# A hybrid decoder layer on eight cores: where the residual of the mixing part is normalised

### Which function is being tuned?

```python
def _layernorm(x, g, b):
    mu = jnp.mean(xf, axis=-1, keepdims=True)
    var = jnp.mean(jnp.square(xf - mu), axis=-1, keepdims=True)
    return (xf - mu) * lax.rsqrt(var + LN_EPS) * g + b

# mixing part: windowed attention A and dilated attention B, gated and projected
m = sigmoid(ga) * (oa @ w_br_a) + sigmoid(gb) * (ob @ w_br_b)
mix = m @ w_o
# post layer
h = _layernorm(ALPHA * x + mix, ln1_g, ln1_b)
u, v = jnp.split(h @ w_up, 2, axis=-1)
a = sum((conv_w[j] * ext[:, j:j + t] for j in range(CONV_W)), conv_b)
f = (gelu(a) * v) @ w_down
y = _layernorm(ALPHA * h + f, ln2_g, ln2_b)
```

### What does the change do?

The mixing part no longer makes the normalised f32 rows. It stores the un-normalised sum, straight from the x buffer, as `h_scr`, and keeps scale and bias of each row in a small tile `rn` that outlives the part. The x buffers are six instead of four, the three `hh` buffers and the gamma and beta rows of the first LayerNorm are gone from the part; a new load into an x buffer waits for the normalisation and for the store from it. `ffn` loads gamma and beta behind the up projection into the buffers of two weight slices, and before a block's residual is added, ScalarE applies scale and bias in place (`norm_h`) and GpSimd multiplies and adds.

```diff
...
+        K.rn = sb("rn", [128, 34], F32)
...
-    lnb = A.alloc([2, D], F32)
-    xs4 = [A.alloc([1, D], F32) for _ in range(4)]
+    xs4 = [A.alloc([1, D], F32) for _ in range(6)]
...
-    hh = [A.alloc([1, D], F32) for _ in range(3)]
...
-                    if q >= 4:
-                        sp.wait_ge(a_hn, 2 * (q - 3))
-                    sp.dma_start(out=xs4[q % 4][0:n, 0, :], in_=xrows(s0, n)).then_inc(d_xs[q % 4], 16)
-
-            for i in range(2):
-                sp.dma_start(out=lnb[:, i, :], in_=I["ln"][i:i + 1, :].partition_broadcast(128)).then_inc(d_lnb, 16)
+                    if q >= NX:
+                        sp.wait_ge(a_hn, q - NX + 1)
+                        sp.wait_ge(d_zs[q % NX], 16 * (q // NX))
+                    sp.dma_start(out=xs4[q % NX][0:n, 0, :], in_=xrows(s0, n)).then_inc(d_xs[q % NX], 16)
...
-                    t_ = hh[q % 3][0:n, 0, :]
-                    pool.wait_ge(a_hn, 2 * (q + 1))
-                    pool.tensor_tensor(out=t_, in0=t_, in1=lnb[0:n, 0, :], op=MUL).then_inc(o_h, 1)
-                    pool.wait_ge(o_h, 2 * q + 1)
-                    pool.tensor_tensor(out=t_, in0=t_, in1=lnb[0:n, 1, :], op=ADD).then_inc(o_h, 1)
-                    pool.wait_ge(o_h, 2 * q + 2)
-                    pool.dma_start(out=h_scr[s0:s0 + n, :], in_=t_).then_inc(d_hh[q % 3], 16)
-            for s in range(3):
-                pool.wait_ge(d_hh[s], 16 * len(range(s, NSUB, 3)))
+                    pool.wait_ge(v_z, 2 * (q + 1))
+                    pool.dma_start(out=h_scr[s0:s0 + n, :], in_=xs4[q % NX][0:n, 0, :]).then_inc(d_zs[q % NX], 16)
+            for s in range(NX):
+                pool.wait_ge(d_zs[s], 16 * len(range(s, NSUB, NX)))
...
-                    if q >= 3:
-                        act.wait_ge(d_hh[q % 3], 16 * (q // 3))
-                    act.activation(out=hb2[q % 2][0:n, 0, :], in_=zx[0:n, 0, :], func=AF.Identity, scale=st_[0:n, 0, 14:15], bias=st_[0:n, 0, 15:16]).then_inc(a_hn, 1)
-                    act.activation(out=hh[q % 3][0:n, 0, :], in_=zx[0:n, 0, :], func=AF.Identity, scale=st_[0:n, 0, 14:15], bias=st_[0:n, 0, 15:16]).then_inc(a_hn, 1)
+                    act.activation(out=hb2[q % 2][0:n, 0, :], in_=zx[0:n, 0, :], func=AF.Identity, scale=rn[0:n, 2 * q:2 * q + 1], bias=rn[0:n, 2 * q + 1:2 * q + 2]).then_inc(a_hn, 1)
...
-                        dve.wait_ge(a_hn, 2 * (q - 1))
+                        dve.wait_ge(a_sq, q - 1)
...
-                    dve.reciprocal(out=st_[0:n, 0, 14:15], in_=st_[0:n, 0, 14:15]).then_inc(v_rs, 1)
+                    dve.reciprocal(out=rn[0:n, 2 * q:2 * q + 1], in_=st_[0:n, 0, 14:15]).then_inc(v_rs, 1)
                     dve.wait_ge(v_rs, 2 * q + 1)
                     dve.wait_ge(v_st, 2 * q + 2)
-                    dve.tensor_scalar(out=st_[0:n, 0, 15:16], in0=st_[0:n, 0, 12:13], scalar1=-1.0, scalar2=st_[0:n, 0, 14:15], op0=MUL, op1=MUL).then_inc(v_rs, 1)
+                    dve.tensor_scalar(out=rn[0:n, 2 * q + 1:2 * q + 2], in0=st_[0:n, 0, 12:13], scalar1=-1.0, scalar2=rn[0:n, 2 * q:2 * q + 1], op0=MUL, op1=MUL).then_inc(v_rs, 1)
...
+    lnb1 = K.wu01
+    rn = K.rn
...
+    lnrow = lambda i: lnb1[i].rearrange("p a b -> p (a b)").bitcast(F32)
...
             sp.wait_ge(p_up, 2 * NC)
             for i in range(2):
                 load_h(sp, i)
+                sp.dma_start(out=lnrow(i), in_=I["ln"][i:i + 1, :].partition_broadcast(128)).then_inc(d_ln1, 16)
             for i in range(2):
                 sp.dma_start(out=lnb2[:, i, :], in_=I["ln"][2 + i:3 + i, :].partition_broadcast(128)).then_inc(d_ln2, 16)
             load_h(sp, 2)
...
+            pool.wait_ge(d_ln1, 32)
+            for i, (s0, n) in enumerate(blks):
+                h_ = hb5[i % 3][0:n, 0, :]
+                pool.wait_ge(a_nh, i + 1)
+                pool.tensor_tensor(out=h_, in0=h_, in1=lnrow(0)[0:n, :], op=MUL).then_inc(o_nh, 1)
+                pool.wait_ge(o_nh, 2 * i + 1)
+                pool.tensor_tensor(out=h_, in0=h_, in1=lnrow(1)[0:n, :], op=ADD).then_inc(o_nh, 1)
...
             gelu(NC - 1)
+
+            def norm_h(i):
+                n = blks[i][1]
+                act.wait_ge(d_hb[i % 3], 16 * (i // 3 + 1))
+                act.activation(out=hb5[i % 3][0:n, 0, :], in_=hb5[i % 3][0:n, 0, :], func=AF.Identity, scale=rn[0:n, 2 * i:2 * i + 1], bias=rn[0:n, 2 * i + 1:2 * i + 2]).then_inc(a_nh, 1)
+
+            norm_h(0)
             act.wait_ge(p_so, 1)
             act.copy(out=so_p[0:2 * NJ, 0, :], in_=bank(4, 128, 0, 0, 2 * NJ)).then_inc(a_so, 1)
             for q, js in enumerate(quads):
                 act.wait_ge(p_so, q + 2)
                 act.copy(out=so_s[0:32, 0, js[0] * 128:(js[-1] + 1) * 128], in_=bank(6 + q % 2, 128 * len(js), 0, 0, 32)).then_inc(a_so, 1)
+            norm_h(1)
             for i, (s0, n) in enumerate(blks):
+                if i + 2 < NBK:
+                    norm_h(i + 2)
                 act.wait_ge(v_s5, 2 * i + 2)
...
-                dve.wait_ge(d_hb[i % 3], 16 * (i // 3 + 1))
+                dve.wait_ge(o_nh, 2 * i + 2)
...
```

More of the change, by code:

```diff
@@ L1190, in mix_ln1 @@
     p_pv, v_ev, a_ev = K.sem("p_pv"), K.sem("v_ev"), K.sem("a_ev")
-    d_lnb, d_gcol = K.sem("d_lnb"), K.sem("d_gcol")
+    d_gcol = K.sem("d_gcol")
+    NX, rn = 6, K.rn
     d_wo = [K.sem("d_wo%d" % c) for c in range(2)]
-    d_xs = [K.sem("d_xs%d" % q) for q in range(4)]
-    d_hh = [K.sem("d_hh%d" % q) for q in range(3)]
+    d_xs = [K.sem("d_xs%d" % q) for q in range(NX)]
+    d_zs = [K.sem("d_zs%d" % q) for q in range(NX)]
     p_g, a_sg, v_gt, o_m, v_m = K.sem("p_g"), K.sem("a_sg"), K.sem("v_gt"), K.sem("o_m"), K.sem("v_m")
     p_mix, v_z, v_st, a_sq, v_rs = K.sem("p_mix"), K.sem("v_z"), K.sem("v_st"), K.sem("a_sq"), K.sem("v_rs")
-    a_hn, o_h, p_hT, v_hT, a_hT = K.sem("a_hn"), K.sem("o_h"), K.sem("p_hT"), K.sem("v_hT"), K.sem("a_hT")
+    a_hn, p_hT, v_hT, a_hT = K.sem("a_hn"), K.sem("p_hT"), K.sem("v_hT"), K.sem("a_hT")
     def xrows(t0, n):
@@ L1224, in _ @@
                 pool.dma_start(out=Wo[:, :, c2 * 512:(c2 + 1) * 512], in_=wov[:, :, c2 * 512:(c2 + 1) * 512]).then_inc(d_wo[c2], 16)
-            pool.wait_ge(d_lnb, 32)
             for ti, (t0, TT_) in enumerate(tiles):
@@ L1276, in h_tr @@
                 hbf_ = hb2[q % 2]
-                pe.wait_ge(a_hn, 2 * q + 1)
+                pe.wait_ge(a_hn, q + 1)
                 if q >= 1:
@@ L1364, in _ @@
                     _, s0, n = subs[q]
-                    st_, zx = st3[q % 2], xs4[q % 4]
+                    st_, zx = st3[q % 2], xs4[q % NX]
                     if k_ >= 2:
@@ L1412, in _ @@
                     _, s0, n = subs[q]
-                    st_, zx = st3[q % 2], xs4[q % 4]
+                    st_, zx = st3[q % 2], xs4[q % NX]
                     if k_ >= 2:
                         hT_evict(of_tile[ti][k_ - 2])
-                    dve.wait_ge(d_xs[q % 4], 16 * (q // 4 + 1))
+                    dve.wait_ge(d_xs[q % NX], 16 * (q // NX + 1))
                     for hf in range(2):
@@ L1488, in ffn @@
     p_so, a_so = K.sem("p_so"), K.sem("a_so")
-    d_ln2 = K.sem("d_ln2")
+    d_ln1, d_ln2, a_nh, o_nh = K.sem("d_ln1"), K.sem("d_ln2"), K.sem("a_nh"), K.sem("o_nh")
     d_hb = [K.sem("d_hb%d" % q) for q in range(3)]
```

### What does the profiler show before the change?

How to read it: one execution, slowest core, us unless ns; L and a number is a source line. 1 busy time by engine, 2 the same in 40 slices (tenths; PEclk the granted TensorE clock), 3 DMA queues, 4 the chain that set the end, 5 groups by cost and what they waited for, 6 DMA issues and landing times. The chain is left out here.

```text
span 1350.6 us, 24992 instructions; the slowest of 8 cores (1337.8 to 1350.6 us)
## 1 busy us (share of the span) xinstructions
PE 1120.2 (83%) x7416; PEld 568.8 (42%) x7416; DVE 678.4 (50%) x1377; ACT 585.0 (43%) x1178; POOL 440.4 (33%) x708
## 2 busy tenths in 40 slices
PE   2779996788876935969696973899999999999996
PEld 1546652334444412434343433444444444444443
DVE  0346563767773321342525252366666666446655
ACT  1457542656664421252525244455555555321111
POOL 2424454878652311281736435011111110000000
PEclk9989997999995967979798997899999999999998
DMA  9996659999733899280816312234434121223331
GB/s 152 137 144 149 152 142 153 126 113 122 100 67 93 166 141 189 43 178 11 168 32 135 65 47 68 40 63 73 86 63 79 32 34 31 78 74 125 112 107 63
DMA packets 146997, 133.44 MB, mean 99 GB/s; under 512 B 63366, under 2 KB 124018, under 8 KB 146802
## 3 DMA queue, kind: packets, MB, share of 16 engines
q0 software_dynamic: 67632, 64.70, 31.6%
q1 hardware_dynamic: 79234, 67.14, 20.4%
HBM read 147.39 MB, written 34.40 MB: 135 GB/s over the span
## 5 line engine op out<-in xcount | busy, mean ns | idle before, releaser
L1585 PE MATMUL psum<-arena 128*128 128x512 bf16 (+1 forms) x1760 | 315.6, 343 | 0.0
L632 PE MATMUL psum<-arena 128*128 128x512 bf16 (+3 forms) x952 | 213.1, 362 | 6.9 <-ACT arena L730 5.2
L1585 PEld LDWEIGHTS psum<-arena 128*128 128x128 bf16 x1760 | 148.4, 98 | 167.2 <-issue 1.7
L1602 PE MATMUL psum<-arena 128*128 128x512 bf16 (+1 forms) x748 | 163.7, 382 | 4.3 <-DVE arena L1682 3.3
L632 PEld LDWEIGHTS psum<-arena 128*128 128x128 bf16 (+1 forms) x952 | 95.6, 118 | 77.2 <-issue 28.4
L1694 DVE SCALAR_TENSOR_TENSOR arena<-arena 128x512 f32<-128x512 f32 x88 | 66.1, 752 | 123.1 <-ACT arena L1657 121.8
L1405 DVE TENSOR_TENSOR arena<-psum,arena 128x512 f32<-128x512 f32 (+1 forms) x80 | 44.2, 593 | 162.1 <-PE psum L1313 113.6
L724 ACT ACTIVATE arena<-psum,arena 128x256 bf16<-128x256 f32 (+1 forms) x320 | 116.4, 458 | 12.0 <-DVE arena L851 12.0
L851 DVE TENSOR_REDUCE arena<-psum 128x2 f32<-128x512 f32 (+1 forms) x160 | 90.3, 606 | 48.9 <-PE psum L682 48.0
L1602 PEld LDWEIGHTS psum<-arena 128*128 128x128 bf16 (+1 forms) x748 | 73.9, 99 | 93.2 <-issue 7.4
L1649 ACT COPY arena<-psum 128x512 f32<-128x512 f32 x88 | 51.6, 587 | 123.2 <-PE psum L1585 114.1
(11 more groups left out here) (195 smaller groups left out, 1580.0 us busy)
## 6 DMA issues: line engine op xcount, KB each, us to landing
arena<-wup POOLq DMA_DIRECT2D x22, 512.0 KB, 6.2
arena<-cb POOLq DMA_DIRECT2D x40, 256.0 KB, 7.3
arena<-xp SPq DMA_DIRECT2D x16, 512.0 KB, 6.0
h_scr<-arena POOLq DMA_DIRECT2D x16, 512.0 KB, 4.0
arena<-h_scr SPq DMA_DIRECT2D x16, 512.0 KB, 4.0
y_p<-arena SPq DMA_DIRECT2D x16, 512.0 KB, 2.9
cb_k<-cb POOLq DMA_DIRECT2D x24, 256.0 KB, 5.4
arena<-cb_k SPq DMA_DIRECT2D x24, 256.0 KB, 4.5
```

The source lines that it names most:

```text
L632: ins = pe.matmul(bank(pc["i"] % 2, pc["n"], 0, 0, pc["ntok"]), pc["x"](kc), pc["W"][:, kc, pc["c0"]:pc["c0"] + pc["n"]], start=(kc == 0), ...
L1585: ins = pe.matmul(bank(2 * (c % 4) + part, TT_), wu[j % 3][:, kc, part * 128:(part + 1) * 128], hTv[:, kc, t0:t0 + TT_], start=(kc == 0), ...
L1602: ins = pe.matmul(bank(b0 + hf, 512, 0, 0, n), gT[:, j, s0:s0 + n], Wd[j][:, hf * 512:(hf + 1) * 512], start=(j == 0), stop=(j == NJ - 1))
```

### How long did it take before?

| what | value |
|---|---|
| time, median of 3 | 1356.98 us |
| profiled execution | 1352.09 us, span of its slowest core 1350.6 us |
| PE / DVE / ACT / POOL busy in the span | 83% / 50% / 43% / 33% |
| 600 to 720 us (mixing): PE busy, granted clock | 104.77 us, 0.94 |
| 720 to 860 us (mixing, start of up projection) | 94.09 us, 0.82 |
| 860 to 1168 us (up projection) | 308.00 us, 1.00 |
| 1240 to 1340 us (down projection) | 99.49 us, 1.00 |
| L1376 ACT, second normalisation, 17 times | 20.9 us, 1227 ns each |
| L1375 ACT, first normalisation, 17 times | 21.1 us, 1242 ns each |
| L1244, L1246 POOL, multiply and add, 17 times each | 40.2 and 39.9 us, 2367 and 2349 ns each |
| store of h_scr, load of h_scr, store of y: issue to landing | 4.0, 4.0, 2.9 us (512 KB each) |
| last eviction of the mixing part, ACT L1347: start, duration | 837.29, 1.29 us |
| store of h_scr of the last block (256 KB) | 2.9 us |
| y of the first two blocks: L1728 starts | 1201.33, 1209.54 us |

### What did the forecast say?

TensorE was to set the pace in the mixing part, and a load ring of 10.7 us a turn, above TensorE's 9.5 us, to bound the down projection. Sum: 1357 - 12.5 + 25 = 1370 us, range 1351 to 1383.

### What happened to the run time?

New time over old: 1.0266, so slower.

The kernel takes 1391.76 us (median of 4 runs, 1388.81 to 1396.26) against 1357.61 us before in the same comparison: 1.0266 times the time before, 95% interval 1.021 to 1.0323. It is slower by 2.7%. In some executions the cores of one die show a lower granted clock and take some per cent longer, whatever the kernel; the times given here are medians of the executions without that.

A forecast was written before the change was run, and what follows sets the result against it.

The forecast's parts named there:

- the ring: Down projection: load of block i+2, its normalisation, square root and y of block i, next load; 10.7 us a turn, 14 turns.
- That the ring might not bind: Strongest counter-case, down projection: load lands soon enough or VectorE's lead suffices; only the mixing part's gain remains, 1345 us.
- GpSimd's 4.7 us a block stays hidden: Down projection: GpSimd's moved work on the residual, 4.7 us a block, was taken to add no time.
- the mixing part's gain: Mixing part: shorter stalls at the tiles plus an earlier last store, 12 to 13 us gained in all.
- the end of the part: Mixing part's end: sum stored before the statistics, so the end goes by the evictions; about 7 us gained.
- The four tiles: Mixing part: less ScalarE and GpSimd work ahead of the evictions, 1.3 us for each 512-token tile, about 5 us.
- the late start of the first y: Down projection: first block ends 2.5 us later, with two activations ahead of its square root.
- +25 us: Down projection: later first block, 14 turns of 10.7 us and two last blocks at 8.2 us end about 25 us later.

### Why was the prediction wrong, though the ring was right?

**The main cause.** The change made the down projection, which TensorE had bounded at 9.5 us a block, turn at 13 us a block. Two things add up there. First, a ring: ScalarE normalises the residual of block i+2 ahead of the square root of block i, its load is issued only behind the y of block i-1, and that y needs the square root of block i-1. Second, inside that ring GpSimd's addition of beta overlaps VectorE's, and VectorE's operation takes 3.18 us instead of 1.23 us. Measured from the first to the last y of 17 blocks: 144.4 us before and 197.5 us after; with GpSimd's two operations left out 166.8 us; with GpSimd's two left out and the load issued ahead of the wait for y as well, 142.1 us. So the ring alone is worth 166.8 - 142.1 = 24.7 us and the meeting inside it 197.5 - 166.8 = 30.7 us. In whole times: 1391.8 us after the change, 1360.4 us without GpSimd's operations, 1346.3 us with the early load alone, 1338.3 us with both.

**Right: the ring in the down projection.** The prediction had this ring, at 10.7 us a turn and 14 turns. With GpSimd's operations left out the 166.8 us are 14 turns and two last blocks of about 8 us: (166.8 - 16) / 14 = 10.8 us. In one turn of that run it was 4.36 us from the issue of the load to the start of the normalisation, 1.15 from there to the square root, 4.89 from the square root to the end of y, and 0.50 to the next issue. That the ring might not bind did not come about; cut at either of two places, by the early load or by the normalisation put behind y, the kernel is faster than before (0.9932 of its time, 0.9903 to 0.9962, and 0.9948, 0.9923 to 0.9972).

**The step that failed: "GpSimd's 4.7 us a block stays hidden".** The prediction put the cost of GpSimd's multiplication and addition at nothing; it was 30.7 us. As a wait for a result it does stay hidden, for VectorE never waits for GpSimd's from 1200 us on. But the two engines ran at the same time on operations with both operands in SBUF. In the trace of the kernel after, GpSimd's addition runs from 1345.37 to 1348.52 us; VectorE's starts at 1346.41 and ends at 1349.59 us, 1.07 us after GpSimd's end. With the early load it starts at 1254.09 us, nearly together with GpSimd's multiplication (1253.93 to 1256.28 us), and ends 1.08 us after that one's end. That is the shape of a block, not of a slowdown: wherever it starts inside GpSimd's operation, it ends the same time after it. The same holds the other way round: GpSimd's addition began 0.93 us before VectorE's multiplication ended, and took 3.15 instead of 2.35 us. The Trainium skill states this (page "SBUF — State Buffer", section "SBUF: two separate sides"): VectorE and GpSimd share one pair of ports, held for a whole instruction, and of VectorE's operations those with two SBUF inputs want it against a GpSimd operation that reads SBUF. By that rule the first comer delays the other by the rest of its run, and the trace agrees to within 0.2 us: VectorE lost 1.95 us where GpSimd had 2.11 us left, GpSimd 0.80 us where VectorE had 0.93 us left.

In the kernel before, these operations of GpSimd met none of that kind. GpSimd had no work in the down projection; it made the same multiplications and additions in the mixing part, and there, on core 7, every operation of VectorE that ran beside one of them had an operand in PSUM or only one large input, and GpSimd's took 2.33 to 2.39 us each. Inside the ring the two engines are locked in phase: ScalarE's normalisation releases GpSimd and its square root right behind releases VectorE, so they meet in the same way at every turn, 2.2 us each time (30.7 / 14).

**Why it cost 31 us and not 8.** The same GpSimd work costs 1346.3 - 1338.3 = 8 us when the load is early, and 1391.8 - 1360.4 = 31 us in the ring. Outside the ring a block in which VectorE is held takes it 9.9 us instead of 7.9 us, only just above TensorE's 9.5 us: from the first to the last y four of eight cores, held in 12 of 17 blocks, took 152.5 us instead of 142.1 us, and the other four, held in 4 of 17, lost nothing (142.0 us). In the ring each delay is added to every turn.

**Too small: the mixing part's gain.** Forecast were 12.5 us, measured 18.8 us on the median core. At the end of the part, where TensorE waited for the last store to land, the forecast was 7 us and the wait went from 11.48 to 1.85 us, 9.6 us. The four tiles gave the other 9.2 us, forecast as 5 us. TensorE's waits at the transposes for ScalarE's evictions fell from 36.6 to 33.5 us in all on core 7. TensorE's granted clock was also higher in the last stretch of the part, 0.89 (720 to 830 us) against 0.83 (720 to 848 us) on that core: the time at the lower of its two levels (1.2 GHz, 0.50 granted) behind the transposes of the second and of the third tile went from 13.7 to 10.2 us each. How much of the 9.2 us is stall and how much is clock was not separated, nor what the six x buffers are worth by themselves.

**Too small: the late start of the first y.** Forecast 2.5 us, measured 33.1 - 27.9 = 5.2 us. The two normalisations ahead of the first square root take 2.37 us, as forecast. The rest the forecast didn't have: TensorE begins the down projection at a lower granted clock. The first 44 matmuls, timeline of the kernel before, core 5, granted clock 1.00:

```profile
1167.35 9.66 PE L1602 MATMUL psum<-arena 128*128 128x512 bf16 x44 [3.26 <-DVE arena L1682]
```

and of the kernel after, core 3, granted clock 0.77:

```profile
1149.01 12.50 PE L1603 MATMUL psum<-arena 128*128 128x512 bf16 x44 [3.27 <-DVE arena L1693]
```

Before, six of the eight cores were at 1.00 there, and cores 0 and 7 took 11.34 us; after, all eight took 12.1 us or more. Why is open.

**The sum.** The forecast had -12.5 us and +25 us. On the median core it was -18.8 + 0.7 + 5.2 + 53.1 = +40.2 us between the profiled executions. The measured medians are 34 us apart, since the profiled execution of before (1352.1 us) was 5.5 us below its median and that of after (1396.3 us) 4.5 us above. Without the meeting the loss of the down projection would have been 5.2 + 22.4 = 27.6 us (22.4 being 166.8 - 144.4), near the 25 us of the forecast; the missing 30.7 us are the meeting of the two engines.

### What carries over to other kernels?

When work is moved into another stage, draw the ring through the program orders of all queues that touch it: an in-order engine that waits for a prefetch ahead of the current block's work, and a queue that issues the prefetch behind the current block's result, make a loop that no single engine's load shows. Then ask of the moved work not only whether it has time, but which engine it will run beside: here a GpSimd operation on SBUF held up a VectorE operation with two SBUF operands by up to 2 us, and inside the loop it did so at every turn. Issuing the load as soon as its buffer is free, or putting the later block's work behind the current one's, was enough here to turn 2.7% slower into 0.7% or 0.5% faster (1346.3 and 1348.6 us).

### What did the runs show of the hardware?

VectorE's 128x1024 f32 operation with both operands in SBUF took 1.23 us alone and 3.18 to 3.28 us beside GpSimd's; GpSimd's went from 2.35 to 3.15 us. VectorE's 128x512 operations with one operand in PSUM took 1.27 us for two, beside a running GpSimd addition (1257.29 us in the run with the early load), and 1.28 us without GpSimd: they were not held up. Which of the two engines comes first, and so which is held, can differ from core to core in one execution of one kernel: with the early load VectorE was held in 12 of 17 blocks on four cores, which needed 152.5 us from the first to the last y, and in 4 of 17 on the others, which needed 142.0 us.
